# Expert loop with the down projection in its own turn, router-weight loads on another queue, and a weight ring of five

## The edit

- `ORDER`, TensorE, ScalarE and VectorE: an expert's `gate_up(e)`, `turn_down(e-1)`, `turn_gate_up(e)`, `down(e)` now follow one another; no `down` of an earlier expert stands in between.
- The three gate and router weight loads are issued by the Sync queue, behind the third ring load, instead of by ScalarE's queue. The Sync queue no longer waits for the `vec2` loads.
- The ring has five buffers (`SLOTS = 5`); which load follows which release changes with it, since the order of the loads stays.

```diff
--- before.py
+++ after.py
@@ -25,7 +25,7 @@
 AP_ = A + C
 RMS_EPS, LN_EPS = 1e-6, 1e-5
 BIG = 1e30
-SLOTS = 6
+SLOTS = 5
 CW = 4096
 HD2 = 64
 W2 = 256
@@ -90,11 +90,8 @@
 ORDER += [("pos", "v"), ("start", "v"), ("css", "a")]
 ORDER += [(n, "a") for n in modulation_groups(1, MOD1_SPLIT[1], 6)]
 ORDER += [(f"xs{k}", "a") for k in range(8)]
-for e in range(NE + 1):
-    ORDER += [(f"GU{e}", "a")] if e < NE else []
-    ORDER += [(f"YT{e - 2}", "v")] if e >= 2 else []
-    ORDER += [(f"Y{e - 1}", "a")] if e >= 1 else []
-    ORDER += [(f"GT{e}", "v")] if e < NE else []
+for e in range(NE):
+    ORDER += [(f"GU{e}", "a")] + ([(f"YT{e - 1}", "v")] if e else []) + [(f"GT{e}", "v"), (f"Y{e}", "a")]
 ORDER += [("0qkv2", "a"), (f"YT{NE - 1}", "v")]
 ORDER += [(f"pw{g}", "a") for g in range(2)] + [(f"yt{g}", "va"[g % 2]) for g in range(8)]
 ORDER += [(f"co{g}", "v") for g in range(4)] + [("ss5", "a")]
@@ -440,8 +437,10 @@
             sp.dma_start(memin, t["mem"][0].rearrange("(t p) n -> p t n", p=P)).then_inc(ld_mem, 16)
             load(*before[1])
             sp.dma_start(ctxin, t["ctx_2"][0].rearrange("(t p) n -> p t n", p=P)).then_inc(ld_ctx, 16)
-            sp.wait_ge(ld_vec2, 16 * len(vec2_loads))
-            for name, pieces, release in before[2:]:
+            load(*before[2])
+            for dst, src in gate_loads:
+                sp.dma_start(dst, src).then_inc(ld_gates, 16)
+            for name, pieces, release in before[3:]:
                 load(name, pieces, release)
             for name, pieces, release in experts + after[:3]:
                 load(name, pieces, release)
@@ -851,15 +850,12 @@
                     turn(b[:, j * P:j * P + P], yS[:, j * P:j * P + P])
                 filled()
 
-            for e in range(NE + 1):
-                if e < NE:
-                    gate_up(e)
-                if e >= 2:
-                    turn_down(e - 2)
-                if e >= 1:
-                    down(e - 1)
-                if e < NE:
-                    turn_gate_up(e)
+            for e in range(NE):
+                gate_up(e)
+                if e:
+                    turn_down(e - 1)
+                turn_gate_up(e)
+                down(e)
 
             pe.wait_ge(ctx_ready, 1)
             weights(pe, "0in0")
@@ -1142,8 +1138,6 @@
             act.dma_start(c1[:, :], t["const1"]).then_inc(ld_const, 16)
             for dst, src in vec1_loads:
                 act.dma_start(dst, src).then_inc(ld_vec1, 16)
-            for dst, src in gate_loads:
-                act.dma_start(dst, src).then_inc(ld_gates, 16)
 
             def take(name, dst, src=None, func=ACT.Copy, **kw):
                 b = full(act, name)
@@ -1281,18 +1275,15 @@
             def starts_at(e, q):
                 return act.value_load(win[0:1, bass.ds(e + q * NE, 1)], min_val=0, max_val=A)
 
-            for e in range(NE + 1):
-                if e < NE:
-                    take(f"GU{e}", guS.rearrange("p (k c) -> p k c", k=4),
-                         lambda b: b[:, :].rearrange("p (c k) -> p k c", k=4))
-                if e >= 1:
-                    take(f"Y{e - 1}", yS)
-                if e < NE:
-                    b = full(act, f"GT{e}")
-                    if e:
-                        emptied(act, f"GT{e - 1}")
-                    act.activation(sG, b[:, :].rearrange("p (k h c) -> p k h c", k=4, h=2)[:, :, 0, :], ACT.Silu)\
-                        .then_inc(silu_ready, 1)
+            for e in range(NE):
+                take(f"GU{e}", guS.rearrange("p (k c) -> p k c", k=4),
+                     lambda b: b[:, :].rearrange("p (c k) -> p k c", k=4))
+                b = full(act, f"GT{e}")
+                if e:
+                    emptied(act, f"GT{e - 1}")
+                act.activation(sG, b[:, :].rearrange("p (k h c) -> p k h c", k=4, h=2)[:, :, 0, :], ACT.Silu)\
+                    .then_inc(silu_ready, 1)
+                take(f"Y{e}", yS)
 
             rows_max = act.value_load(mxc[0:1, 0:1], min_val=0, max_val=S)
             with act.If(rows_max > C):
@@ -1753,15 +1744,14 @@
                 taken(dve.tensor_copy(o, b[:, :].rearrange("p (j h c) -> p h j c", j=4, h=2)))
 
             rows(0)
-            for e in range(NE + 1):
+            for e in range(NE):
                 if e + 1 < NE:
                     rows(e + 1)
-                if e >= 2:
-                    collect(e - 2)
-                if e < NE:
-                    b = full(dve, f"GT{e}")
-                    dve.wait_ge(silu_ready, e + 1)
-                    taken(tt_(aT, sG, b[:, :].rearrange("p (k h c) -> p k h c", k=4, h=2)[:, :, 1, :], ALU.mult))
+                if e:
+                    collect(e - 1)
+                b = full(dve, f"GT{e}")
+                dve.wait_ge(silu_ready, e + 1)
+                taken(tt_(aT, sG, b[:, :].rearrange("p (k h c) -> p k h c", k=4, h=2)[:, :, 1, :], ALU.mult))
             collect(NE - 1)
 
             rows_max = dve.value_load(mxc[0:1, 0:1], min_val=0, max_val=S)
```

## What the kernel has to compute

```python
def hier_moe(h, w_rg, b_rg, w_re, b_re, w_gate, w_up, w_down):   # h: (256, 1024)
    g_logits = h @ w_rg + b_rg                       # 4 groups, top 1
    e_logits = (h @ w_re + b_re)                     # 32 experts, top 2 of the 8 of the group
    ...                                              # tokens sorted by expert
    def expert_block(args):
        xb, e = args
        return (jax.nn.silu(xb @ w_gate[e]) * (xb @ w_up[e])) @ w_down[e]
    # w_gate, w_up: (32, 1024, 512); w_down: (32, 512, 1024): 2 MiB each for one expert
```

## The kernel as it stood

| what | value |
|---|---|
| measured, median of 3 | 1357.16 us |
| the profiled execution's own time | 1361.68 us |
| its span in the trace | 1359.9 us |
| TensorE matmul busy | 1212.4 us (89%) |
| VectorE, ScalarE busy | 23%, 15% |
| read from HBM | 301.09 MB, 222 GB/s over the span |
| chain that ended last | PE 78%, issue 7%, DMA 6%, DVE 5%, ACT 3% |

### Profiler output for the unedited kernel

The page is one execution under the profiler, slowest core; times in us unless marked ns, Lnnn a source line. Parts: engine busy times, 40 slices in busy tenths (PEclk is TensorE's granted clock), DMA queues, the critical chain, the costliest instruction groups (busy, mean ns, idle before and its releaser), DMA issues.

```text
span 1359.9 us, 11988 instructions
## 1 busy us (share of the span) xinstructions
PE 1212.4 (89%) x4999; PEld 685.4 (50%) x4999; DVE 306.2 (23%) x689; ACT 210.0 (15%) x400; POOL 17.9 (1%) x37
## 2 busy tenths in 40 slices
PE   3999999989999888888877888889999999989988
PEld 3855737877753233232322223337554655448857
DVE  2240226112450010000111000104222051242241
ACT  1112122003221010000110000111110052001140
POOL 3100000000000000000000000000000000000000
PEclk9999989999889888888989899989999999999989
DMA  9935366333366999989999999992100116101300
GB/s 289 297 133 185 125 217 248 111 120 122 142 280 257 416 390 379 404 374 408 414 403 405 389 400 407 396 386 73 60 1 0 62 62 247 62 31 61 124 1 31
DMA packets 66457, 302.94 MB, mean 223 GB/s; under 512 B 6174, under 2 KB 9058, under 8 KB 53858
## 3 DMA queue, kind: packets, MB, share of 16 engines
q1 hardware_dynamic: 61776, 299.77, 56.0%
q0 software_dynamic: 1200, 1.39, 0.9%
q10 hardware_dynamic: 3426, 0.98, 0.4%
HBM read 301.09 MB, written 1.05 MB: 222 GB/s over the span
## 4 chain that ended last, share of the span: by engine, by line
PE 78%; issue 7%; DMA 6%; DVE 5%; ACT 3%; ACTq 1%; DVEq 0%
PE bank L497 75%; DMA ring<-in_w_gate_dram 6%; PE bank L500 3%; ACTq L1146 1%; DVE sm L1641 1%; DVE ring L1418 1%; ACT ar L1151 1%; ACT ring L1151 1%; DVE ar L1418 1%; DVE rs L1442 0%; ACT ring L1250 0%; ACTq L1144 0%; DVE sm L1422 0%; DVE ar L1426 0%; ACT H L1151 0%
## 5 line engine op out<-in xcount | busy, mean ns | idle before, releaser
L497 PE MATMUL bank<-ring,ar 128*64 128x512 f32 (+2 forms) x1688 | 407.1, 625 | 92.1 <-issue 85.7
L497 PEld LDWEIGHTS bank<-ring,ar 128*64 128x64 f32 (+1 forms) x1688 | 140.9, 148 | 316.1 <-issue 307.6
L497 PE MATMUL bank<-H,ring 128*128 128x256 f32 (+1 forms) x872 | 245.6, 443 | 9.8 <-DVE H L1426 6.1
L1151 ACT ACTIVATE ar<-bank 128x512 f32<-128x512 f32 (+3 forms) x172 | 98.0, 586 | 876.6 <-PE bank L497 825.9
L497 PEld LDWEIGHTS bank<-H,ring 128*128 128x128 f32 x872 | 169.0, 194 | 84.3 <-issue 61.8
L497 PE MATMUL bank<-ring,H 128*128 128x512 f32 (+1 forms) x512 | 175.4, 503 | 3.9 <-DVE H L1422 3.9
L497 PE MATMUL bank<-ar,ring 128*128 128x256 f32 (+1 forms) x512 | 140.7, 437 | 3.2 <-issue 1.3
L497 PEld LDWEIGHTS bank<-ring,H 128*128 128x128 f32 x512 | 97.6, 191 | 79.6 <-issue 72.6
L497 PEld LDWEIGHTS bank<-ar,ring 128*128 128x128 f32 x512 | 98.1, 192 | 45.2 <-issue 32.2
L1753 DVE COPY ar<-bank 128x512 f32 x32 | 22.2, 692 | 300.1 <-PE bank L500 300.0
L500 PEld LDWEIGHTS bank<-c,ar 128*128 128x128 f32 (+1 forms) x440 | 49.5, 143 | 65.3 <-issue 60.3
(11 more groups left out here) (187 smaller groups left out, 492.9 us busy)
## 6 DMA issues: line engine op xcount, KB each, us to landing
ring<-in_w_gate_dram SPq DMA_DIRECT2D x32, 2048.0 KB, 13.2
ring<-in_w_up_dram SPq DMA_DIRECT2D x32, 2048.0 KB, 17.6
ring<-in_w_down_dram SPq DMA_DIRECT2D x32, 2048.0 KB, 9.2
ring<-in_w_in_dram SPq DMA_DIRECT2D x16, 2048.0 KB, 16.6
ring<-in_w_mod_dram SPq DMA_DIRECT2D x12, 2048.0 KB, 8.0
ring<-in_w_out_dram SPq DMA_DIRECT2D x6, 2048.0 KB, 7.9
ring<-in_w_kv_x_dram SPq DMA_DIRECT2D x4, 2048.0 KB, 8.1
ring<-in_w_q_x_dram SPq DMA_DIRECT2D x2, 2048.0 KB, 10.5
```

Source lines behind the costliest of these rows:

```text
L497: last[0] = pe.matmul(o, lhsT, rhs, start=start, stop=stop)
L1151: act.activation(dst, src, func, **kw).then_inc(a_drained, 1)
```

## Measured

New time over old: 0.9726, so faster.

The changed kernel takes 1317.88 us (median of 4 runs, 1316.69 to 1323.27), against 1357.99 us for the kernel before in the same series; the measured ratio is 0.9726 (the two medians alone give 0.9705), with a 95% interval of 0.9677 to 0.9774.

A forecast was written before the change was run, and what follows sets the result against it. The prediction took TensorE's wait for the first normalisation to bound the start and weight loads the expert loop. Its terms, 8 + 9 - 4 + 3 = 16 us less, gave 1341 us, range 1328 to 1354 us.

The forecast's parts named there:

- The loop is bound by its weights, and the new order hides in the idle time: Expert loop: weight loads take 15.9 us a turn; the exposed 1.5 us per expert fits inside 5.12 us idle.
- The gain per turn, up to 0.5 us, counted as 9 us in all: Expert loop: better-fed loads take 15.4 against 15.9 us for each of 28 experts, counted as 9 us gained.
- The well-fed rate: Expert loop: DMA engines at 0.99 with 409 GB/s while well fed, against 0.94 with 395 GB/s.
- 4 to 5 us of work in the queue at each refill: Expert loop: work left with six buffers in the old order, against about 8 us with five in the new.
- The start, counted as 8 us: Kernel start: without router loads on ScalarE the first projection starts about 9 us earlier, counted as 8 us gained.
- One buffer less ahead of the loop, 4 us lost: Ahead of the expert loop: one buffer less is loaded in advance, costing 4 us.
- The end of the loop, 3 us gained: End of the expert loop: the last down no longer follows a skewed turn, giving 3 us.
- Elsewhere the loads had slack: Outside the terms counted: loads have slack; no gain or loss was counted.
- The way to the other side, five buffers that are really missed: Expert loop: each expert pays the exposed 1.5 us, 48 us against 11 gained, 1394 us; slower by over 1%: chance 0.07.

## Looking back

### Why the prediction was right in direction and wrong in size

**The main cause.** The expert loop is bound by its weight loads, and before the change their queue ran empty about once in two experts. Three loads went out together only after the down projection of an earlier expert, 11.3 us into a turn or 14.1 us when gate and up ran at the low clock, and when the queue had drained by then the DMA engines stood nearly still for 0.8 to 4 us. In the new order two loads go out 7.1 us and one 13.2 us into the turn, the engines stay at 427 to 428 GB/s instead of 392 to 396, and a turn is 14.76 us instead of 15.83 us: 29.9 us over 28 turns. That it is this supply of loads, and not the order of the work, is shown by a kernel that kept the old order of work and six buffers and only placed each down load behind the next expert's gate and up loads. Its turns were 14.77 us at 427 GB/s, and it took 1325.14 us against 1356.11 us.

**The loop is bound by its weights, and the new order hides in the idle time: right for the 28 steady turns, not for the ramp.** In the steady turns 1.07 us of newly exposed wait ahead of down cost nothing; TensorE still waits 1.52 us for weights in each turn. In the first three turns there was less idle time to hide in: with the new order and six buffers they took 41.2 us instead of 38.0 us. The prediction had put this cost at nothing.

**The gain per turn, up to 0.5 us, counted as 9 us in all: this term was mis-sized, and it is the step that failed.** It measured 1.07 us a turn and 29.9 us in all. The well-fed rate was read from a window of the kernel before at a DMA share of 0.99 and 409 GB/s, and taken for the ceiling. The window lay in the loop and was not full either: in slices of 1.25 us its rate falls to 170 GB/s at one refill and to 184 GB/s at another. The rate with a queue that never empties was 428 GB/s, 6.29 MB in 14.7 us. Then the result, 14 us for 28 turns by that figure, was counted as 9 us without a reason. Just before, the prediction had said that the old pattern left 4 to 5 us of work in the queue at each refill, and the new one would leave 8 us. Both were too much. The time from issue to landing of the first load of a refill is 7.5 us with an empty queue; before the change it was 9.1 us on average and after it 12.4 us, so by this estimate 1.6 us and 4.9 us of work were left. And the average hides that turns alternated: many long turns with a slow gate and up (8.6 to 10 us instead of 7.09 us) left nothing at all, and nine of 27 refills landed their first load in 7.2 to 7.9 us. The one turn that the prediction's rows show, 17.0 us, was a long one. Two turns side by side, or the issue times of the loads, would have shown it. The Trainium skill ("DMA: Bandwidth & Descriptors", "Where 436 GB/s comes from") puts the ceiling of the SBUF ports at about 435 GB/s; the 428 GB/s here agree within 2%. By that figure, as an estimate, a turn would be 14.5 us. The same section has the HBM side bind such loads at about 358 GB/s; the measurement decides against that for this one core, which drew 392 GB/s and more even before the change.

**The start, counted as 8 us: right in its mechanism, somewhat small.** It was 12 us in the traces. ScalarE no longer spends 12.99 us on issuing one load of router weights before its first copy. Besides, the norm sum itself fell from 6.32 to 3.64 us. With the loads moved alone the kernel took 1345.69 us against 1356.11 us. The Trainium skill says ("DMA: Bandwidth & Descriptors", "Rules for kernel authors") that spreading loads over queues saves only the issuing engine's time. The trace agrees: the three loads held the Sync queue for 24.0 us, longer than the 14.1 us that they had held ScalarE's, and what was gained is ScalarE's time.

**One buffer less ahead of the loop, 4 us lost: right in size.** In the new order the stretch from the first gate and up to the next block took 468.1 us with five buffers and 463.0 us with six, 5.0 us. The 3.7 us by which the ramp grew are near the forecast by chance only: most of them, some 3.2 us, come from the new order. **The end of the loop, 3 us gained: somewhat small,** 5.4 us, of which 2 us are the last gate and up at full speed (7.09 instead of 9.07 us). Elsewhere the loads had slack, as said, save for a little at the first projection, which now waits for its weights.

**The way to the other side, five buffers that are really missed: it didn't happen, but the ring was nearer to it than it looked.** Five buffers in the old order took 1499.17 us, 20.5 us a turn. In the new order six buffers instead of five took 1317.6 us against 1317.88 us, no difference that these runs can show, though in the traces the sixth buffer is worth 5 us in the loop.

**What stays open** is how much of the lost microsecond came from the low clock. With two throwaway matmuls in each wait the old kernel had turns of 15.1 us in a stretch at full clock, and 15.54 us on average; with none 15.8 us. So the late release costs something at either clock, and the low clock makes it worse (in that stretch 0.3 us of the lost microsecond were left), but for the unchanged kernel the shares were not separated.

### What to carry to other kernels

In a ring with one queue of loads, a load waits for its own buffer and for the release of every load in front of it. Put the loads in the order in which their buffers come free, and look at the time from one issue to the next and at the gaps of the DMA engines in slices under a microsecond, not only at the mean share: 0.94 to 0.95 busy looks nearly full, and 1 us in every 15.8 was lost. Don't take the best rate seen in a stretch that is itself starved for the ceiling. And count buffers together with the order of releases: five instead of six cost some 5 us of the loop in one order, which the times of the whole kernel didn't show, and 143 us in the other.

### What the runs showed of the hardware that was not expected

- One core alone drew 426 to 430 GB/s from HBM for 400 us on end; the kernel before had never shown more than 416 in a slice of its page.
- TensorE's clock and the loads work on each other. Before the change, after waits of 2.3 to 5.9 us the 32 gate and up matmuls of a turn took 8.6 to 10 us, and after waits of up to 1.7 us they took 7.09 us. The slow ones released the buffers later still. In other kernels waits of 2.7 to 2.8 us were followed by either. In the kernel with five buffers and the old order, with some 7.1 us of waiting in every turn, the granted clock was 0.83 to 0.84 throughout the loop. This and the 0.50 in the next point agree with the two levels that the Trainium skill names ("TensorE: Matmul & The Clock Gate", "Part 1: The HAM clock gate"), 1.2 GHz when little is done and 2.4 GHz when busy.
- The clock fell also where TensorE had hardly waited. With six buffers in the new order the granted clock was 0.50 from 1050 to 1060 us, behind 24 small matmuls and a wait of 0.96 us; with five buffers it was 1.00 behind the same 24 and the same wait. The next 32 matmuls, the same in both, took 18.38 us instead of 10.58 us, and the rest of that kernel was 8.4 us longer. What decides between the two isn't shown. It may be much of the scatter between runs of one kernel.
- The issue of a load can hold its queue far longer than the 0.3 to 0.5 us that a load of 2,048 KB takes in the expert loop. The 128 KB of router weights took 12.99 us on ScalarE's queue, behind two small loads of 0.40 and 0.69 us; on Sync's queue, behind large loads, the same three took 9.54, 10.36 and 4.11 us. So the time isn't a property of the load alone; the small pieces of these loads are the likely reason, but no run here shows it.
